# Operator products four powers at a time, masks four groups at a time, and another order of the weight casts

## The edit

- `Pr`, `Pi`, `Qr`, `Qni` are made for four powers in one instruction (128x1024) instead of one (128x256), with `t1` and `t2` as scratch and fewer waits between dependent instructions.
- The turning frame `Etab` is made after the operators instead of before them.
- The in-chunk operator's psum tiles hold four groups each (8 tiles instead of 32), and the mask is applied to four groups in one instruction.
- The steps at which the generators yield to the feed-forward tiles are others.
- The GpSimd-issued casts start at tile 36 instead of 50 and follow other counts.

```diff
-    number(*[("R", g) for g in range(32)])
+    number(*[("R", g4) for g4 in range(8)])
...
-        gtmp = Uf[:, 0:128]
+        gtmp = Uf[:, 0:512].rearrange("p (g x) -> p g x", g=4)
...
                 pe.wait_ge(pro_dve, 5)
-                for g in range(32):
...
-                    key = ("R", g)
-                    begin(key)
-                    pe.matmul(bank(key)[:, 0:128], lhsT=Pr[hs, gp, :], rhs=Qr[hs, gp, :], start=True, stop=False)
-                    pe.matmul(bank(key)[:, 0:128], lhsT=Pi[hs, gp, :], rhs=Qni[hs, gp, :], start=False, stop=True).then_inc(m_full, 1)
-                    if g % 6 == 5:
+                for g4 in range(8):
+                    key = ("R", g4)
+                    begin(key)
+                    for g in range(4 * g4, 4 * g4 + 4):
...
+                        pe.matmul(o, lhsT=Pr[hs, gp, :], rhs=Qr[hs, gp, :], start=True, stop=False)
+                        ins = pe.matmul(o, lhsT=Pi[hs, gp, :], rhs=Qni[hs, gp, :], start=False, stop=True)
+                    ins.then_inc(m_full, 1)
+                    if g4 in (0, 1, 3, 5):
                         yield
...
+                def four(o_r, o_i, x_r, x_i, half, ks, last):
+                    o_r, o_i, y_r, y_i = by_power(o_r, half), by_power(o_i, half), powers(0, ks), powers(1, ks)
+                    tt(o_r, by_channel(x_r), y_r, ALU.mult)
+                    tt(t1, by_channel(x_i), y_i, ALU.mult)
+                    tt(o_i, by_channel(x_i), y_r, ALU.mult)
+                    step(tt(t2, by_channel(x_r), y_i, ALU.mult))
+                    yield
+                    step(tt(o_r, o_r, t1, ALU.subtract))
+                    last(tt(o_i, o_i, t2, ALU.add))
+                    yield
...
+                yield from four(Pr, Pi, bbr, bbi, 0, slice(7, 3, -1), step)
+                yield from four(Pr, Pi, bbr, bbi, 1, slice(3, None, -1), maps_ready)
+                for half in range(2):
+                    yield from four(Qr, Qni, s5c[:, 0, :, :], s5c[:, 1, :, :], half, slice(1 + 4 * half, 5 + 4 * half), step)
+                step(ts(Qni, Qni, -1.0, None, ALU.mult))
+                dve.tensor_copy(out=Qs[:, :, 0, :], in_=Qr)
+                step(dve.tensor_copy(out=Qs[:, :, 1, :], in_=Qni))
+                yield
                 for L in (1, 2, 4, 8, 16, 32):
...
-                for s in range(8):
-                    k = 7 - s
-                    cs = slice(s * 16, (s + 1) * 16)
-                    ins = cmul(Pr[:, :, cs], Pi[:, :, cs], bbr, bbi, bc(pw[:, k, 0, :], 16), bc(pw[:, k, 1, :], 16), T1)
...
-                    if s % 2 == 1:
-                        yield
-                for t in range(8):
-                    cs = slice(t * 16, (t + 1) * 16)
-                    step(cmul(Qr[:, :, cs], Qni[:, :, cs], s5c[:, 0, :, :], s5c[:, 1, :, :], bc(pw[:, t + 1, 0, :], 16), bc(pw[:, t + 1, 1, :], 16), T1))
-                    if t % 2 == 1:
-                        yield
...
-                    tt(gtmp, bank(key)[:, 0:128], cmask[:], ALU.mult).then_inc(m_free[tiles[key] % 3], 1)
+                    tt(gtmp, bank(key).rearrange("p (g x) -> p g x", g=4), cmask[:].unsqueeze(1).to_broadcast([128, 4, 128]),
+                       ALU.mult).then_inc(m_free[tiles[key] % 3], 1)
...
-            pool.wait_ge(f_full, 50)
+            pool.wait_ge(f_full, 36)
             pool.dma_start(out=wpool[:], in_=wpool_d).then_inc(wpool_in, 16)
-            casts_behind((52, "glu"), (54, "wout0"), (57, "wout1"), *[(60 + 4 * j, "f2_up%d" % j) for j in range(10)],
-                         (97, "f2_up10"), (99, "proj"), (101, "f2_dn0"), (103, "f2_dn1"))
+            casts_behind((38, "glu"), (42, "wout0"), (45, "wout1"), (47, "f2_up0"), (49, "f2_up1"), (51, "f2_up2"), (53, "f2_up3"),
+                         (56, "f2_up4"), *[(35 + 5 * j, "f2_up%d" % j) for j in range(5, 11)],
+                         (90, "proj"), (94, "f2_dn0"), (97, "f2_dn1"), (99, "f2_dn2"), (101, "f2_dn3"), (103, "f2_dn4"))
...
-                    casts_behind(*[(108 + 4 * d, "f2_dn%d" % d) for d in range(2, 8)], (142, "gate0"), (146, "gate1"))
+                    casts_behind((112, "f2_dn5"), (120, "f2_dn6"), (126, "f2_dn7"), (142, "gate0"), (146, "gate1"))
```

More of the change, by code:

```diff
@@ L627, in prologue @@
                 pe.wait_ge(pro_dve, 5)
-                for g in range(32):
-                    gp = g % 16
-                    hs = slice((g // 16) * 64, (g // 16) * 64 + 64)
-                    key = ("R", g)
+                for g4 in range(8):
+                    key = ("R", g4)
                     begin(key)
-                    pe.matmul(bank(key)[:, 0:128], lhsT=Pr[hs, gp, :], rhs=Qr[hs, gp, :], start=True, stop=False)
-                    pe.matmul(bank(key)[:, 0:128], lhsT=Pi[hs, gp, :], rhs=Qni[hs, gp, :], start=False, stop=True).then_inc(m_full, 1)
-                    if g % 6 == 5:
+                    for g in range(4 * g4, 4 * g4 + 4):
+                        gp = g % 16
+                        hs = slice((g // 16) * 64, (g // 16) * 64 + 64)
+                        o = bank(key)[:, (g % 4) * 128:(g % 4 + 1) * 128]
+                        pe.matmul(o, lhsT=Pr[hs, gp, :], rhs=Qr[hs, gp, :], start=True, stop=False)
+                        ins = pe.matmul(o, lhsT=Pi[hs, gp, :], rhs=Qni[hs, gp, :], start=False, stop=True)
+                    ins.then_inc(m_full, 1)
+                    if g4 in (0, 1, 3, 5):
                         yield
@@ L1475, in prologue, with by_power, powers @@
-                for t in range(8):
-                    cs = slice(t * 16, (t + 1) * 16)
-                    step(cmul(Qr[:, :, cs], Qni[:, :, cs], s5c[:, 0, :, :], s5c[:, 1, :, :], bc(pw[:, t + 1, 0, :], 16), bc(pw[:, t + 1, 1, :], 16), T1))
-                    if t % 2 == 1:
-                        yield
+                def by_power(dst, half):
+                    return dst[:, :, half * 64:half * 64 + 64].rearrange("p g (s c) -> p g s c", s=4)
+                def powers(ri, ks):
+                    return pw[:, ks, ri, :].rearrange("p k g -> p g k").unsqueeze(3).to_broadcast([128, 16, 4, 16])
@@ new lines, in by_channel @@
+                def by_channel(a):
+                    return a.unsqueeze(2).to_broadcast([128, 16, 4, 16])
+                t1, t2 = (a.rearrange("p (g s c) -> p g s c", g=16, s=4) for a in (Uf, Sf))
+                def four(o_r, o_i, x_r, x_i, half, ks, last):
[8 more added lines that the diff above has]
+                    yield
@@ L1480, in prologue, with maps_ready @@
+                def maps_ready(ins):
+                    ins.then_inc(pro_dve, 1)
+                    dve.wait_ge(pro_dve, 4)
+                yield from four(Pr, Pi, bbr, bbi, 0, slice(7, 3, -1), step)
+                yield from four(Pr, Pi, bbr, bbi, 1, slice(3, None, -1), maps_ready)
+                for half in range(2):
+                    yield from four(Qr, Qni, s5c[:, 0, :, :], s5c[:, 1, :, :], half, slice(1 + 4 * half, 5 + 4 * half), step)
                 step(ts(Qni, Qni, -1.0, None, ALU.mult))
-                yield
@@ L1482, in prologue @@
-                step(dve.tensor_copy(out=Qs[:, :, 0, :], in_=Qr))
+                dve.tensor_copy(out=Qs[:, :, 0, :], in_=Qr)
                 step(dve.tensor_copy(out=Qs[:, :, 1, :], in_=Qni))
                 yield
+                for L in (1, 2, 4, 8, 16, 32):
+                    er0, ei0 = Etab[:, 0, 0:L, :], Etab[:, 1, 0:L, :]
+                    br = Etab[:, 0, L - 1, :].unsqueeze(1).to_broadcast([128, L, 16])
+                    bi = Etab[:, 1, L - 1, :].unsqueeze(1).to_broadcast([128, L, 16])
+                    dr, di = Etab[:, 0, L:2 * L, :], Etab[:, 1, L:2 * L, :]
+                    step(tt(dr, er0, br, ALU.mult))
+                    step(tt(TE[:, 0:L, :], ei0, bi, ALU.mult))
+                    step(tt(dr, dr, TE[:, 0:L, :], ALU.subtract))
+                    step(tt(di, er0, bi, ALU.mult))
+                    step(tt(TE[:, 0:L, :], ei0, br, ALU.mult))
+                    step(tt(di, di, TE[:, 0:L, :], ALU.add))
+                    if L in (4, 16, 32):
+                        yield
@@ L1503, in prologue @@
                         yield
-                for g in range(32):
-                    key = ("R", g)
+                for g4 in range(8):
+                    key = ("R", g4)
                     dve.wait_ge(*full(key))
-                    if g > 0:
-                        dve.wait_ge(rt_ready, g)
-                    tt(gtmp, bank(key)[:, 0:128], cmask[:], ALU.mult).then_inc(m_free[tiles[key] % 3], 1)
+                    if g4 > 0:
+                        dve.wait_ge(rt_ready, 4 * g4)
+                    tt(gtmp, bank(key).rearrange("p (g x) -> p g x", g=4), cmask[:].unsqueeze(1).to_broadcast([128, 4, 128]),
+                       ALU.mult).then_inc(m_free[tiles[key] % 3], 1)
                     dve.wait_ge(*freed(key))
[L1512 to L1516, removed]
+                    for g in range(4 * g4, 4 * g4 + 4):
```

(5 more changed lines are left out.)

## The program it belongs to

```python
for i in range(DEPTH):                       # DEPTH = 1
    h = h + 0.5 * swiglu(rmsnorm(h, ffn1_norm), w1, w3, w2)          # 1024 -> 2816 -> 1024
    z = rmsnorm(h, mix_norm) @ w_in
    y_ssm = s5_mixer(z[..., :512], ...)      # 32 groups of 16 channels, 64 complex states each
    y_pool = pool_mixer(z[..., 512:], ...)
    h = h + concat(rmsnorm(y_ssm), rmsnorm(y_pool)) @ w_out
    h = h + 0.5 * swiglu(rmsnorm(h, ffn2_norm), ...)
    gate = sigmoid(rmsnorm(h, ple_gate_norm) @ w_ple_gate)
    h = h + gate * rmsnorm(p @ w_ple_proj, ple_norm)
return rmsnorm(h, final_norm)

# in s5_mixer: abar = exp(lam * dt), bbar = (abar - 1) / lam * b
# s[t] = abar * s[t-1] + bbar @ u[t];  y[t] = Re(c @ s[t]) + d * u[t]
```

## Baseline

| | |
|---|---|
| median of 3 runs | 2729.48 us (2725.58 to 2752.85) |
| the profiled execution's own time | 2726.27 us |
| its span, slowest core (5) | 2724.7 us |
| spans of the 8 cores | 2703.8 to 2724.7 us |
| PE / DVE / ACT / POOL busy | 90% / 45% / 37% / 9% |

### Profiler output for the unedited kernel

One profiled execution on the slowest core, in us unless ns is written; L12 is line 12 of the kernel. 1 busy time (PEld: TensorE's weight loads), 2 busy tenths in 40 slices (PEclk: granted clock), 3 DMA queues, 4 the chain that ended last, 5 costly groups with the idle time before them and its releaser, 6 DMA issues.

```text
span 2724.7 us, 37782 instructions; the slowest of 8 cores (2703.8 to 2724.7 us)
## 1 busy us (share of the span) xinstructions
PE 2461.5 (90%) x13064; PEld 1119.6 (41%) x13064; DVE 1222.0 (45%) x2295; ACT 999.1 (37%) x1457; POOL 249.9 (9%) x214
## 2 busy tenths in 40 slices
PE   4579775879999999999999999999999999979895
PEld 1244332334444444444444444444444444434342
DVE  3773441343444544364434544364435443453323
ACT  4433331242533444252524344243424253223542
POOL 0000000100301012000301020100300030000203
PEclk9789887889999999999999999999999999999997
DMA  8768999588365435554465436544464535423451
GB/s 280 255 219 236 192 159 173 168 157 205 135 196 192 156 138 183 184 168 161 151 206 177 163 124 194 197 144 166 136 224 163 178 126 192 155 76 121 146 166 72
DMA packets 103031, 465.24 MB, mean 171 GB/s; under 512 B 11584, under 2 KB 11968, under 8 KB 70848
## 3 DMA queue, kind: packets, MB, share of 16 engines
q1 hardware_dynamic: 73296, 385.10, 42.9%
q0 software_dynamic: 8096, 24.77, 7.3%
q10 hardware_dynamic: 21456, 52.96, 5.8%
HBM read 451.39 MB, written 58.72 MB: 187 GB/s over the span
## 4 chain that ended last, share of the span: by engine, by line
PE 79%; DMA 8%; DVE 7%; issue 2%; ACT 2%; POOL 1%; SPq 0%; ACTq 0%; DVEq 0%; POOLq 0%
PE psum L423 38%; PE psum L436 22%; PE psum L404 12%; DMA sb_wslots<-wscratch 5%; DVE sb_R L1342 2%; PE psum L543 2%; PE psum L392 2%; DMA sb_hT<-wpack 2%; DMA sb_e_bf<-wpack 1%; PE psum L452 1%; PE psum L454 1%; DVE sb_vpool L1342 1%; DVE sb_R L1627 1%; DVE sb_hid L1342 1%; ACT L872 0%
## 5 line engine op out<-in xcount | busy, mean ns | idle before, releaser
L423 PE MATMUL psum<-sb_hnF,sb_wslots 128*128 128x512 bf16 x5632 | 1282.8, 384 | 55.7 <-DVE sb_hid L1342 37.2
L423 PEld LDWEIGHTS psum<-sb_hnF,sb_wslots 128*128 128x128 bf16 x5632 | 548.8, 99 | 727.7 <-issue 94.8
L436 PE MATMUL psum<-sb_hid,sb_wslots 128*128 128x512 bf16 x2816 | 626.5, 385 | 40.7 <-DMA sb_wslots<-wscratch 40.7
L1342 DVE TENSOR_TENSOR sb_hid<-sb_silu_t,psum 128x512 bf16<-128x512 f32 x352 | 241.7, 687 | 785.7 <-PE psum L423 643.0
L436 PEld LDWEIGHTS psum<-sb_hid,sb_wslots 128*128 128x128 bf16 x2816 | 278.0, 99 | 384.3 <-issue 61.8
L885 ACT ACTIVATE sb_silu_t<-psum 128x512 f32<-128x512 f32 x352 | 210.1, 597 | 413.0 <-PE psum L423 403.8
L863 ACT ACTIVATE sb_sqF<-sb_hT 128x512 bf16<-128x512 f32 x200 | 122.9, 628 | 613.3 <-DVE sb_hT L1388 602.6
L1388 DVE SCALAR_TENSOR_TENSOR sb_hT<-psum,sb_hT 128x512 f32<-128x512 f32 x128 | 88.5, 691 | 480.1 <-PE psum L436 480.1
L1979 POOL TENSOR_TENSOR sb_R<-sb_R,sb_rstdE 128x512 f32<-128x512 f32 x64 | 92.0, 1438 | 1239.1 <-DVE sb_R L1557 1239.1
L404 PE MATMUL psum<-sb_hnM,sb_wslots 128*128 128x512 bf16 x768 | 177.4, 385 | 24.1 <-ACT sb_vpool L876 14.7
L404 PEld LDWEIGHTS psum<-sb_hnM,sb_wslots 128*128 128x128 bf16 x768 | 75.8, 99 | 118.3 <-issue 31.0
(11 more groups left out here) (125 smaller groups left out, 1746.7 us busy)
## 6 DMA issues: line engine op xcount, KB each, us to landing
sb_wslots<-wscratch SPq DMA_DIRECT2D x211, 1024.0 KB, 5.2
sb_wslots<-wscratch SPq DMA_DIRECT2D x120, 704.0 KB, 4.6
sb_yT<-x SPq DMA_DIRECT2D x112, 256.0 KB, 6.4
sb_hT<-wpack SPq DMA_DIRECT2D x17, 1024.0 KB, 12.6
sb_hT<-x ACTq DMA_DIRECT2D x64, 256.0 KB, 4.2
out<-sb_hT ACTq DMA_DIRECT2D x64, 256.0 KB, 3.4
wscratch<-wpack POOLq DMA_DIRECT2D x15, 1024.0 KB, 46.9
wscratch<-sb_wslots ACTq DMA_DIRECT2D x13, 1024.0 KB, 10.2
```

Source lines behind the costliest of these rows:

```text
L423: ins = pe.matmul(up_bank(m, second), lhsT=slot_of(blk)[:, o:o + 128], rhs=hnF[:, k, :], start=k == 0, stop=k == 7)
L436: ins = pe.matmul(dn_bank(dt_), lhsT=slot_of(blk)[:, k * 128:(k + 1) * 128], rhs=hid[:, k, :], start=k == 0, stop=k == NM - 1)
L1342: return dve.tensor_tensor(out=o, in0=a, in1=b, op=op)
```

## On the chip

Run time stayed within half a per cent, down by 0.27%.

| | before | after |
|---|---|---|
| median, 20 runs each on one chip | 2730.22 us | 2724.24 us |
| ratio after / before, 95% interval | | 0.9973 (0.9960 to 0.9986) |
| profiled execution, own time | 2726.27 us | 2721.55 us |
| its span, slowest core | 2724.7 us | 2720.0 us |
| DVE busy / instructions | 1222.0 us / 2295 | 1198.3 us / 2199 |

The account below looks back on a forecast made before the run. VectorE's products were taken to bound 105 to 180 us, full DMA engines the time behind 230 us. Three quarters of a joint 46 us ceiling gave 2729 - 35 = 2694 us, range 2672 to 2718.

Parts of the forecast that it names:

- VectorE's products: Operators' products, 105 to 180 us: 96 instructions taking 51 us become 24 taking 29 to 33 us, about 20 us less.
- 46 us of idle engine time: DMA engines' free time between 105 and 230 us, taken as about the ceiling for casts and VectorE's part together.
- three quarters of it, 35 us: Share of the 46 us ceiling counted as the whole change's gain, giving 2729 - 35 = 2694 us.
- the strongest way to a slower kernel: Advanced casts delay first down projection's direct loads and `sb_e_bf` by 50 us, outweighing gains: 2745 us; no separate chance given.
- DMA work bounds the stretch: Behind 230 us the DMA engines are full; one reload from `wscratch`, sharing them with the casts, holds the chain 31 us.
- busy for only 13 to 21 of them: TensorE's busy time in every 25 us from 105 to 180 us, while VectorE is busy 20 to 22.
- Masks: Fewer mask instructions, but made while TensorE is 24 of 25 us busy, so counted as nothing.

Follow-up runs that it names:

- run 26: Not a run label: words of "let TensorE run 26 us ahead", about the kernel after with its first cast held until the direct loads were through; ratio 0.9937.

## Looking back

### Why the prediction was wrong

**The main cause of the small gain.** The whole of it, about 7 us of 2730 (ratio 0.9973), comes from VectorE's products; the moved casts bring nothing. With VectorE's side alone and the casts where they were, the ratio to the kernel before is 0.9959 (0.9944 to 0.9974), some 11 us; with the products for four powers alone it is 0.9947 (0.9927 to 0.9966); with the casts moved alone it is 1.0013 (0.9999 to 1.0027). The step that failed is the use of the DMA engines' idle time: the forecast took 46 us of idle engine time from 105 to 230 us and counted three quarters of it, 35 us, together with VectorE's share, as time off the end.

**Idle DMA time is not time that TensorE can get back.** A part of it the casts could not even reach: 17 of the 46 us lie before 155 us, and the first cast was issued at 156 us. The rest they did fill. But they started at a point when the last f32 loads of the first feed-forward part and of `w_in` were still to come, and TensorE needs those first. Loads of 704 KB took 18.7 us instead of 8.0 (7.8 again, with the casts held back), and TensorE went from 15 us ahead of the old kernel to 32 us behind. With the casts moved alone it fell 47 us behind. In both cases some 47 us were lost this way. They were then given back, since fewer casts stood in the way of the later reloads: TensorE's waits for reloads from `wscratch` between 170 and 660 us (core 5) fell from 64 us to 19 us, and to 18 us with the casts moved alone. The balance was nil, or a few us lost. Held back until the direct loads were through, the casts let TensorE run 26 us ahead; then, nine of them having been issued at once, it waited 71 us for reloads, 34 us of it in one piece. The forecast named, as the strongest way to a slower kernel, a delay of 50 us of just these loads. It did happen and was right in size; wrong was that the later reloads would not pay for it.

The Trainium skill, "DMA: Bandwidth & Descriptors", section "Issuing engines are not separate DMA queues", says that DMAs started from ScalarE, SyncE or GpSimd end up on the same 16 engines and interleave. The traces agree: with casts issued by GpSimd beside them, loads issued by SyncE took more than twice as long to land (18.7 us against 8.0).

**DMA work bounds the stretch: right, in part.** The forecast said that the engines are full behind 230 us and that the bytes stay the same. With 19 of the casts left out the old kernel is 2.2% faster (0.9784, 0.9755 to 0.9812), and TensorE's waits for reloads between 170 and 660 us fall from 64 us to 5.1 us. But of some 143 us that these casts hold the engines, only some 59 us came off the time. The conclusion drawn from it was wrong: what the two ways of moving the casts show is that an earlier place shortens the waits for reloads and lengthens those for direct loads, and a later one does the reverse.

**VectorE's products: right in cost, too large in effect.** The 1.2 to 1.38 us estimated for a product of 1024 elements were 1.22 us, and 51 us became 29 us. Of these 22 us 12.5 reached TensorE (products alone: ratio 0.9947, 0.9927 to 0.9966). Some 10 us of that lead arise between 106 and 129 us of the old kernel, while `Pr` and `Pi` are made (97 to 124 us), and hardly more after that. While the second half, `Qr` and `Qni`, is made, TensorE was already 21.3 of 25 us busy at a granted clock of 1.00, and with the products alone no product of this half stands in the chain of waits; so the shorter half brought next to nothing. That figure stood in the rows of the forecast, which averaged over it: "busy for only 13 to 21 of them".

The Trainium skill, "VectorE: DVE Perf Modes", section "The TRN2 errata — SBUF-src ops pay a fixed extra latency per instruction", gives (N + 151) / 0.96 ns for an f32 `tensor_tensor`, checked there at N of 512 and 2048. An estimate from it is 424 ns at 256 elements, 691 at 512 and 1224 at 1024. The traces agree within 1%, with 425, 686 and 1219 ns.

**Masks: rightly left out.** VectorE's whole side has, beside the products, masks for four groups, the frame put last and the other yields, and it shows no gain over the products alone (0.9959 against 0.9947, on two chips, with intervals that overlap).

**What stays open.** With the first cast held until after the direct loads the timed ratio was 0.9937 (0.9919 to 0.9956), better than the kernel after (0.9973), while the trace of one execution, the slowest of the four that can be compared, shows it 3 us under the old kernel at the end. Whether that order is really better, and what it would give if the nine casts then due were not issued at once, was not tried further. Whether the moved casts cost a few us or nothing is not resolved either.

### What to carry to other kernels

Before work is moved into an engine's idle time, ask what else will want that engine in the same microseconds and which of the two is needed first: a mean share of 0.6 says nothing of that, while the issue-to-landing times and the list of loads still to come do. Where a shared engine is the bound over a long stretch, as here, reordering its work can merely shift the waits; leaving the work out, as an experiment, gives the ceiling in one run (here some 59 us, for casts that hold the engines for 143). And a saving on a side engine is to be counted stretch by stretch: only where the main engine is idle for it.

### What the runs showed of the hardware

- A cast from f32 to bf16 between two places of HBM is dear in engine time: 19 of them wrote 24.77 - 7.47 = 17.3 MB and took some 143 us of all 16 engines (by the time of their packets), 8 us per MB written, about 120 GB/s. The profile's MB and GB/s count the bf16 bytes written, but each cast also reads twice as much: without the 19 casts HBM reads fell from 451.39 to 416.78 MB and writes from 58.72 to 41.42 MB. By the bytes read it is about 240 GB/s. In the kernel before, in stretches with casts (250 to 480 us), the engines moved 163 to 204 GB/s (counted so) at a share of 0.97 to 1.00; between 55 and 80 us, with direct loads and no casts, 347 GB/s at 0.99.
- What TensorE lost in these waits was more than the wait. After the change, behind waits of 7.6 and 10.4 us the next 22 matmuls took 7.23 and 6.97 us. In the kernel before, 110 of them without a wait took 23.91 us, 4.8 us for 22. From 230 to 255 us the granted clock was 0.67 after the change (1.00 before), a mean between the two levels of 1.2 and 2.4 GHz.

TensorE's matmuls after the change in order of time (start, duration, count, idle before and its releaser):

```profile
231.50 7.23 PE L436 MATMUL psum<-sb_hid,sb_wslots 128*128 128x512 bf16 x22 [7.61 <-ACT sb_wslots L981]
249.09 6.97 PE L436 MATMUL psum<-sb_hid,sb_wslots 128*128 128x512 bf16 x22 [10.37 <-ACT sb_wslots L981]
```

and before:

```profile
225.46 23.91 PE L436 MATMUL psum<-sb_hid,sb_wslots 128*128 128x512 bf16 x110
```
